# Down-projection of a fused transformer step: eight block products per weight tile pair against seven, in two passes

## The edit

The four sample tiles are computed as seven block products (in the manner of Strassen and Winograd) of a two by two split: tokens 0 to 255 and 256 to 511; hidden block k and hidden block k + 11; the two halves of the output columns. A first pass over the 11 pairs of hidden blocks does the three products that need no sums of weights (P1, P2, P3, of two token tiles each), and the four plain products of the prompt tile: 30 matmul instructions for a pair. A second pass over the same 11 pairs loads the weights again, VectorE makes three sums of weight blocks for each pair, and the four other products (P5, P7, P6, P4) follow: 24 matmul instructions for a pair. In the last three pairs of the second pass the order is product by product. Weights have three sets of high and low parts. GpSimd makes the low parts of all four weight units of a pair in the first pass, and of three in the second, where VectorE makes the fourth. VectorE also makes the sums of activations (`third`, `second_fourth`, `first_of`) and their low parts. The banks are combined after each pass by ScalarE copies, VectorE and GpSimd; in the second pass GpSimd has six steps of this between its weight units (`merged`), and VectorE four (`context_out`). The convolution of the last hidden block works in SBUF in place of PSUM. Stores are issued by SyncE in place of ScalarE.

```diff
@@ -51,9 +51,16 @@
 C_UP = C_OUT + 8
 N_PLAIN = 2
 C_WIN = C_UP + 2 * N_PLAIN
+KH = NF // 2
+N_DOWN = 2 * KH
 H_DOWN = HX + C_WIN + 7 * (NF - N_PLAIN)
 L_DOWN = C_WIN + 6 * (NF - N_PLAIN)
-N_DOWN = NF
+S_DOWN = 2 * M_PAIRS + 2 * (NF - N_PLAIN)
+T_DOWN = S_DOWN + 4 * KH
+P_DOWN = 2 * M_PAIRS + 2 + 2 * (NF - N_PLAIN)
+E_DOWN = M_PAIRS + 2 * N_PLAIN + NF - N_PLAIN
+N_LAST = 3
+W_SETS = 3
...
-DOWN_BANK = {(0, 0): ("PA", 0), (1, 0): ("PA", 1), (2, 0): ("PA", 2), (3, 0): ("PA", 3), (4, 0): ("PJ", 0),
-             (0, 1): ("PJ", 1), (1, 1): ("PJ", 2), (2, 1): ("PJ", 3), (3, 1): ("PA", 0), (4, 1): ("PA", 1)}
+D_BANK = {"P1": (("PJ", 2), ("PJ", 3)), "P2": (("PA", 0), ("PA", 1)), "P3": (("PA", 2), ("PA", 3)), "C": (("PJ", 1), ("PJ", 0)),
+          "P5": (("PJ", 2), ("PJ", 3)), "P7": (("PA", 0), ("PA", 1)), "P6": (("PA", 2), ("PA", 3)), "P4": (("PJ", 1), ("PJ", 0))}
...
+            def down_low(n, units, ready):
+                pool.wait_ge(hi_done, H_DOWN + ready)
+                val = d_raw[n % 2] if n < KH else d_val[n % W_SETS]
+                pool.tensor_tensor(d_lo[n % W_SETS][:, units, :], val[:, units, :], d_hi[n % W_SETS][:, units, :].bitcast(F32),
+                                   ALU.subtract).then_inc(lo_done, 1)
+            pool.wait_ge(lo_done, L_DOWN)
+            for n in range(KH):
+                down_low(n, slice(0, 2), 2 * n + 1)
+                down_low(n, slice(2, 4), 2 * n + 2)
+            def merged(i, step):
+                if step == 0:
+                    pool.wait_ge(ev_set, E_DOWN + 4)
+                    pool.tensor_tensor(as_rows(ev2[:, i, :]), as_rows(ev2[:, i, :]), kept(0, i), ALU.add).then_inc(pooled_set, 1)
+                elif step == 1:
+                    pool.wait_ge(gates_in, 32)
+                    pool.wait_ge(pooled_set, P_DOWN + 3 * i + 1)
+                    pool.tensor_tensor(ev2[:, i, :], ev2[:, i, :], g2_rows[:, 0, 0:BANK], ALU.mult).then_inc(pooled_set, 1)
+                else:
+                    pool.wait_ge(pooled_set, P_DOWN + 3 * i + 2)
+                    pool.tensor_tensor(x2[:, i, 0:BANK], x2[:, i, 0:BANK], ev2[:, i, :], ALU.add).then_inc(pooled_set, 1)
+            for k in range(KH):
+                n = KH + k
+                pool.wait_ge(sum_set, T_DOWN + 3 * k + 2)
+                down_low(n, slice(0, 2), 2 * n + 1)
+                pool.wait_ge(sum_set, T_DOWN + 3 * k + 3)
+                down_low(n, slice(2, 3), 2 * n + 2)
+                if 1 <= k < 7:
+                    merged((k - 1) // 3, (k - 1) % 3)
...
-            for n in range(N_DOWN):
-                c, q = n // 11, n % 11
-                pe.wait_ge(lo_done, L_DOWN + n + 1)
-                if c == 0:
-                    pe.wait_ge(actlo_set, 2 * q + 2)
-                slot = n % 2 ^ 1
-                w_hi, w_lo = (wide(w) for w in ((whi[:, slot, :, :], wlo[:, slot, :, :]) if n else (first_hi, first_lo)))
-                for t in range(NT) if n else (4, 0, 1, 2, 3):
-                    if n == 0:
-                        pe.wait_ge(add_set, ADDED[("U3", "C21", "C12", "C11", "U2")[t], NF - 1])
-                    if n == 11 and t >= 3:
-                        pe.wait_ge(y_set, t - 2)
-                    for k in range(2):
-                        a_hi, a_lo = (x.unsqueeze(1) for x in (act_high(2 * q + k), act_low(2 * q + k)))
-                        mm = token_major(DOWN_BANK[t, c], a_hi, a_lo, 0, t, w_hi[:, k, :], w_lo[:, k, :],
-                                         q == 0 and k == 0, q == 10 and k == 1)
-                    if q == 10:
-                        mm.then_inc(dn_done, 1)
-                if q != 10:
-                    mm.then_inc(dn_ps, 1)
+            def down(out, x_hi, x_lo, n, unit, start, stop):
+                w_hi, w_lo = d_hi[n % W_SETS][:, unit, :], d_lo[n % W_SETS][:, unit, :]
+                pe.matmul(out, x_hi, w_hi, start=start, stop=False)
+                pe.matmul(out, x_hi, w_lo, start=False, stop=False)
+                return pe.matmul(out, x_lo, w_hi, start=False, stop=stop)
...
+            for n in range(KH):
+                slot, last = n % W_SETS, n == KH - 1
+                t_hi, t_lo = c_hi[slot][:, 0, :], c_lo[slot][:, 0, :]
+                s_hi4, s_lo4 = c_hi[slot][:, 1, :], c_lo[slot][:, 1, :]
+                pe.wait_ge(lo_done, L_DOWN + 2 * n + 1)
+                pe.wait_ge(actlo_set, PART_LOW["rows", n])
+                if n == 0:
+                    pe.wait_ge(prod_set, NF - 1)
+                for i in range(2):
+                    mm = down(d_bank("P1", i), tile_of(a_hi[slot][:, 0, :], i), tile_of(a_lo[slot][:, 0, :], i), n, 0, n == 0, last)
+                if last:
+                    mm.then_inc(dn_done, 1)
+                pe.wait_ge(actlo_set, PART_LOW["last", n])
+                if n == 0:
+                    pe.wait_ge(add_set, ADDED["U2", NF - 1])
+                for c in range(2):
+                    mm = down(d_bank("C", c), tile_of(t_hi, 0), tile_of(t_lo, 0), n, c, n == 0, False)
+                mm.then_inc(dn_ps, 1)
+                pe.wait_ge(lo_done, L_DOWN + 2 * n + 2)
+                if n == 0:
+                    pe.wait_ge(add_set, ADDED["C21", NF - 1])
+                for i in range(2):
+                    mm = down(d_bank("P2", i), tile_of(a_hi[slot][:, 1, :], i), tile_of(a_lo[slot][:, 1, :], i), n, 2, n == 0, last)
+                if last:
+                    mm.then_inc(dn_done, 1)
+                mm = down(d_bank("C", 0), tile_of(t_hi, 1), tile_of(t_lo, 1), n, 2, False, last)
+                if last:
+                    mm.then_inc(dn_done, 1)
+                pe.wait_ge(actlo_set, PART_LOW["fourth", n])
+                if n == 0:
+                    pe.wait_ge(add_set, ADDED["C11", NF - 1])
+                for i in range(2):
+                    mm = down(d_bank("P3", i), tile_of(s_hi4, i), tile_of(s_lo4, i), n, 3, n == 0, last)
+                if last:
+                    mm.then_inc(dn_done, 1)
+                mm = down(d_bank("C", 1), tile_of(t_hi, 1), tile_of(t_lo, 1), n, 3, False, last)
+                mm.then_inc(dn_ps, 1)
+            def sum_part(name, k):
+                row = k if name in ("P5", "P7") else k + KH
+                cols = slice(0, 2 * P) if name in ("P5", "P6") else slice(2 * P, 4 * P)
+                hi = (e_hi if name in ("P5", "P6") else s_hi)[k][:, 0 if name in ("P5", "P7") else 1, :]
+                return hi, prod_lo[:, row, cols]
+            def sum_product(name, k, i):
+                hi, lo = sum_part(name, k)
+                return down(d_bank(name, i), tile_of(hi, i), tile_of(lo, i), KH + k, D_UNIT[name], k == 0, k == KH - 1)
+            def sum_ready(name, k):
+                n = KH + k
+                if name == "P4":
+                    pe.wait_ge(actlo_set, PART_LOW["weight", k])
+                else:
+                    pe.wait_ge(lo_done, L_DOWN + 2 * n + (2 if name == "P6" else 1))
+                if name in ("P5", "P6"):
+                    pe.wait_ge(actlo_set, PART_LOW["early", k])
+                else:
+                    pe.wait_ge(actlo_set, PART_LOW["sums", k])
+            for k in range(KH - N_LAST):
+                for p, name in enumerate(("P5", "P7", "P6", "P4")):
+                    sum_ready(name, k)
+                    if k == 0:
+                        pe.wait_ge(ev_set, E_DOWN + {"P5": 2, "P7": 4, "P6": 7, "P4": 8}[name])
+                    for i in range(2):
+                        mm = sum_product(name, k, i)
+                    if p % 2:
+                        mm.then_inc(dn_ps, 1)
+            for name in D_LAST:
+                for i in range(2):
+                    for k in range(KH - N_LAST, KH):
+                        if i == 0:
+                            sum_ready(name, k)
+                        mm = sum_product(name, k, i)
+                    mm.then_inc(dn_done, 1)
...
+            def down_high(n, h):
+                units = slice(2 * h, 2 * h + 2)
+                if n < KH:
+                    act.wait_ge(raw_in[n % 2 ^ 1], raw_down(n))
+                else:
+                    act.wait_ge(sum_set, T_DOWN + 3 * (n - KH) + (3 if h else 1))
+                if n == 0:
+                    product_done("P5", NF - 1)
+                elif n == 1:
+                    product_done("P7", NF - 1)
+                elif n == 2:
+                    product_done("P2", NF - 1)
+                else:
+                    act.wait_ge(dn_ps, 2 * (n - W_SETS) + h + 1)
+                val = d_raw[n % 2] if n < KH else d_val[n % W_SETS]
+                act.activation(d_hi[n % W_SETS][:, units, :], val[:, units, :], ACT.Copy).then_inc(hi_done, 1)
...
+            near_, far_ = slice(0, 2 * P), slice(2 * P, 4 * P)
+            def third(k):
+                dve.wait_ge(prod_set, k + 1)
+                dve.tensor_tensor(prod[:, k, far_], prod[:, k, near_], prod[:, k, far_], ALU.subtract).then_inc(sum_set, 1)
+            def second_fourth(k):
```

(217 more changed lines are left out.)

166 lines of the change are left out of this document (96 added, 70 removed).

## What the kernel has to compute

```python
def conv_ffn(h, w_up, w_conv, b_conv, w_down):
    u = h @ w_up                                  # 1024 -> 2 * 2816
    u = conv1d(u, w_conv) + b_conv                # three taps along the tokens, per channel
    a, g = jnp.split(u, 2, axis=-1)
    return (a * jax.nn.silu(g)) @ w_down          # 2816 -> 1024

x = x + gt2 * conv_ffn(h2, w_up, w_conv, b_conv, w_down)
```

## Baseline

| what | value |
|---|---|
| time, median of 3 runs | 971.25 us (970.98 to 972.01) |
| span of the profiled execution | 968.6 us |
| PE busy | 952.3 us (98%), 7513 matmuls |
| DVE busy | 603.2 us (62%) |
| POOL busy | 503.9 us (52%) |
| ACT busy | 434.7 us (45%) |
| chain that ended last | PE 87%, DVE 5%, SP queue 2%, issue 2% |
| granted TensorE clock | 9 tenths or more in all 40 slices |
| last matmul of the down-projection starts | 964.30 us |

### Profiler output for the unedited kernel

How to read it: one execution, slowest core, us unless ns; L and a number is a source line. 1 busy time by engine, 2 the same in 40 slices (tenths; PEclk the granted TensorE clock), 3 DMA queues, 4 the chain that set the end, 5 groups by cost and what they waited for, 6 DMA issues and landing times.

```text
span 968.6 us, 18808 instructions
## 1 busy us (share of the span) xinstructions
PE 952.3 (98%) x7513; PEld 866.9 (89%) x7513; DVE 603.2 (62%) x1087; ACT 434.7 (45%) x683; POOL 503.9 (52%) x361
## 2 busy tenths in 40 slices
PE   6999999999999999999999999999999999999998
PEld 5799899977888899999987999999999999888886
DVE  6508359963575769434937998777777778903002
ACT  5244165523766564342404465555555556511110
POOL 1386723323332317772724378888888885433331
PEclk9999999999999999999999999999999999999999
DMA  9896222126011133888641313222222222322331
GB/s 335 270 157 97 78 76 55 58 77 185 23 30 38 45 86 100 265 251 296 236 152 44 88 45 87 88 86 84 82 83 82 83 83 72 121 81 82 105 107 55
DMA packets 127826, 108.20 MB, mean 112 GB/s; under 512 B 8342, under 2 KB 104571, under 8 KB 127483
## 3 DMA queue, kind: packets, MB, share of 16 engines
q1 hardware_dynamic: 122728, 99.81, 34.1%
q0 software_dynamic: 1696, 3.25, 2.3%
q10 hardware_dynamic: 3315, 3.94, 1.1%
HBM read 101.45 MB, written 4.47 MB: 109 GB/s over the span
## 4 chain that ended last, share of the span: by engine, by line
PE 87%; DVE 5%; SPq 2%; issue 2%; POOL 1%; ACT 1%; DMA 1%; DVEq 0%; POOLq 0%; ACTq 0%
PE PA L1649 6%; PE PA L1647 6%; PE PA L1648 6%; PE PJ L923 6%; PE PJ L928 5%; PE PJ L924 5%; PE PA L1533 3%; PE PA L1535 3%; PE PA L1534 3%; PE PJ L1533 3%; PE PJ L1535 3%; PE PJ L1534 3%; PE PJ L1441 2%; PE PA L1367 2%; PE PJ L1442 2%
## 5 line engine op out<-in xcount | busy, mean ns | idle before, releaser
L713 POOL TENSOR_TENSOR wlo<-wraw,whi 128x1024 fp32r<-128x1024 f32 x53 | 133.1, 2513 | 257.4 <-ACT whi L1704 167.4
L923 PE MATMUL PJ<-h_hi,whi 128*128 128x320 f32 x336 | 104.8, 320 | 0.1
L924 PE MATMUL PJ<-h_lo,whi 128*128 128x320 f32 x336 | 101.1, 309 | 0.0
L928 PE MATMUL PJ<-h_hi,wlo 128*128 128x320 f32 x336 | 76.5, 309 | 0.0
L1704 ACT ACTIVATE whi<-wraw 128x1024 fp32r<-128x1024 f32 x39 | 41.0, 1052 | 71.8 <-PE PJ L928 23.2
L923 PEld LDWEIGHTS PJ<-h_hi,whi 128*128 128x128 f32 x336 | 63.0, 188 | 5.8 <-issue 3.6
L2220 ACT ACTIVATE whi<-wraw 128x1024 fp32r<-128x1024 f32 x21 | 22.3, 1060 | 98.6 <-PE PA L1535 51.6
L924 PEld LDWEIGHTS PJ<-h_lo,whi 128*128 128x128 f32 x336 | 63.1, 188 | 0.0
L880 POOL TENSOR_TENSOR behind<-behind_val,behind 128x512 fp32r<-128x512 f32 x40 | 52.0, 1301 | 19.0 <-ACT behind L2199 19.0
L1649 PE MATMUL PA<-h_hi,behind 128*128 128x320 f32 x192 | 59.3, 309 | 0.0
L928 PEld LDWEIGHTS PJ<-h_hi,wlo 128*128 128x128 f32 x336 | 56.1, 188 | 0.0
(11 more groups left out here) (593 smaller groups left out, 3234.3 us busy)
## 6 DMA issues: line engine op xcount, KB each, us to landing
wraw<-in_w_in_dram SPq DMA_DIRECT2D x72, 256.0 KB, 3.2
ada_rest<-in_w_ada_dram SPq DMA_DIRECT2D x32, 512.0 KB, 6.1
wraw<-in_w_up_dram SPq DMA_DIRECT2D x48, 256.0 KB, 3.8
wraw<-in_w_down_dram SPq DMA_DIRECT2D x42, 256.0 KB, 3.0
raw_even<-in_w_up_dram SPq DMA_DIRECT2D x40, 256.0 KB, 3.6
ada<-in_w_ada_dram SPq DMA_DIRECT2D x16, 512.0 KB, 7.5
out_dram<-x ACTq DMA_DIRECT2D x10, 256.0 KB, 2.1
x_rows<-in_x_sample_dram SPq DMA_DIRECT2D x2, 1024.0 KB, 6.5
```

What stands on the lines that cost most here:

```text
L713: pool.tensor_tensor(wlo[:, slot, 0:k, :], wraw[:, slot, 0:k, :], whi[:, slot, 0:k, :].bitcast(F32), ALU.subtract).then_inc(lo_done, done)
L923: pe.matmul(out, whi[:, slot, w0 + k, :], hi(k)[:, tok], start=start and k == k0, stop=False)
L924: pe.matmul(out, whi[:, slot, w0 + k, :], lo(k)[:, tok], start=False, stop=False)
L928: mm = pe.matmul(out, wlo[:, slot, w0 + k, :], hi(k)[:, tok], start=False, stop=stop and k == k1 - 1)
```

## On the chip

Change in run time: +4.9%.

The changed kernel takes 1018.93 us (median, 1018.06 to 1019.15) against 971.28 us: the ratio is 1.0487, with a 95% interval of 1.0472 to 1.0502. It is 4.9% slower, 47.6 us.

A forecast was written before the change was run, and what follows sets the result against it. VectorE and GpSimd, slowing each other in SBUF operations, were expected to replace TensorE as the limit. Saving 14.7 us but adding 4 + 5 + 15 + 4 + 2 us gave 987 us, range 960 to 1000.

The forecast's parts named there:

- 30 us of costs: Whole change: added work, mostly on VectorE and GpSimd, costs 30 us against 14.7 us saved on TensorE.
- 66 matmuls fewer save 14.7 us: Down-projection: going from 660 to 594 matmuls at 0.222 us each saves 14.7 us if TensorE never waits.
- VectorE loses time to GpSimd in such operations: Operations with all operands in SBUF: VectorE loses about three quarters of GpSimd's working time.
- three quarters of GpSimd's time: From one stretch before the change: eleven low parts took VectorE 4.6 us extra while GpSimd worked 6.0 us.
- The 3.6 us that the prediction has for VectorE: First-pass pair: VectorE's 2,560 columns in eight operations take about 3.6 us, scaled from 0.73 us.
- The start and the first pass: Down-projection: about 4 us ahead of the third pair, plus 5 us over the first pass.
- 7.2: First-pass pair: 3.6 us of VectorE plus 0.75 x 4.8 of GpSimd give 7.2 us, against TensorE's 6.7.
- The second pass, its merging steps and the last weight set: Second pass: 15 us over its pairs, 4 for GpSimd's six merging steps, 2 for the last weight set.
- the 6.8 predicted: Second-pass pair: VectorE's about 4.0 us and GpSimd's 3.7 us give 6.8 us, against TensorE's 5.3.
- the sum had 4: Second pass: GpSimd's six merging steps of 1.29 us each, not all counting, add 4 us.
- The strongest way to the other side: VectorE and GpSimd slow each other little, TensorE stays the limit: about 963 us; chance of faster 0.34.

## Afterwards

### Why the prediction was wrong in size and right in direction and main mechanism

The kernel took 1018.9 us in place of 971.3. The main cause of the loss: in the changed down-projection VectorE, in operations with two inputs in SBUF, stands still while GpSimd reads SBUF, and so the two engines' work adds up to more than TensorE's. With each of GpSimd's subtractions for the low parts of the down-projection's weights replaced by two fills with zeros, which only write, and nothing else changed, the kernel took 970.0 us. With three fills, which keep GpSimd busy for longer than the subtractions, it took 975.0. The Trainium skill (SBUF — State Buffer, "Who interferes with whom") states that a VectorE instruction with two SBUF inputs contends with a GpSimd instruction that reads SBUF, not with one that only writes it. The same page of the Trainium skill ("Summary: rules for kernel authors") says that in this case the second one to issue fully blocks until the first finishes. The traces here agree: a sum of 256 columns took 2.02 us in the mean beside subtractions and 0.43 beside fills, and one that started 0.07 us behind a subtraction of about 2.46 us took 2.60.

The prediction was 987 us, within 960 to 1000: 14.7 us saved, and 30 us of costs. The costs measured 63.7 us. Step by step:

- **TensorE limits the kernel before, and 66 matmuls fewer save 14.7 us.** Right: at full clock the saving is 15.4 us (150.0 us of matmuls before; 593 steps of 0.227 us after).
- **VectorE loses time to GpSimd in such operations.** Right, and the main cause. The prediction took three quarters of GpSimd's time as lost, from one stretch. In a pair of hidden blocks in the first pass VectorE's operations need about 3.5 us (so many where GpSimd is idle), the pair took 7.84, and GpSimd worked for 4.92: nine tenths were lost. (The 3.6 us that the prediction has for VectorE agree with this, but the scaling that it names gives less: 2,560 columns at 0.73 us for 640 are 2.9 us.)
- **The start and the first pass cost 4 + 5 = 9 us.** Too small: the first pass began 1.7 us later than the down-projection did before, and its 330 matmuls took 93.7 us (816.00 to 909.69) where 330 x 0.227 is 74.9, so 18.8 us more: 20.5 us in all. Of the 18.8 us, 10.3 lie ahead of the third pair (at 839.97 us), the wait for it alone being 7.4 us, and 8.4 in the nine pairs from there on, which took 7.84 us each, not 7.2. With the fills in this pass alone the time fell by 22.8 us, and the wait ahead of the third pair to 1.8 us.
- **The second pass, its merging steps and the last weight set cost 15 + 4 + 2 = 21 us.** Too small: until the last set was there, at 991.87 us, TensorE had done 198 of the 264 matmuls, which needs 44.9 us, in 82.2: a loss of 37.2 us, and 1.6 more behind it. A pair without a merging step repeated after 7.0 us, close to the 6.8 predicted. Three things were mis-sized. First, the merging: five pairs took 8.1 to 8.8 us, 8.0 more in all than five at 7.03, where the sum had 4; in four of them VectorE too had a step of combining banks (1.77 us, such as the one at 926.44 us, beside GpSimd), and the sum had no term for these. Second, the change of pass, which had no term either: TensorE waited 3.5 us there, since the copies of the banks stood in ScalarE's queue behind a part of the new weights. Third, the end: with three pairs done product by product, TensorE can start only three matmuls on each set that arrives, so it waited 3.0, 5.5 and 5.4 us there, with 42 matmuls (9.5 us) that would have filled the waits if each pair were finished before the next. The third alone was not worth much: with one pair in this order in place of three, the last matmul came 8.9 us sooner and the kernel took 1017.1 us, as the final sums then lay open.
- **What the sum did not have.** First, TensorE's clock: after its longer waits the granted clock was at the lower level, 1.2 of 2.4 GHz, for some stretches (0.62 of full speed in the mean from 980 to 1000 us), and some 60 matmuls started 0.40 us apart in the mean, 44 of them about 0.43: 10.3 us over 0.227 each, contained in the losses above. Second, the end: from the last matmul's start to the end of the span are 8.7 us in place of 4.3, so 4.4 us, as the last sums on VectorE and GpSimd are longer.
- **The strongest way to the other side was 963 us, if the two engines slowed each other little.** With the slowing by the subtractions taken away by fills the kernel took 970.0 us, no faster than before (ratio 0.9993, 0.9983 to 1.0003). The matmuls' saving was used up there by pauses (8.8 us), starts further apart after them, mostly at the lower clock (3.8 us), and the longer end (3.4 us). So even without the main cause this form of the change gains nothing.

The direction and the limiting engine were right; the failed step is the sum of the costs, 30 us against 63.7. The start and the first pass measured 20.5 us for 9, the second pass with its merging steps and last sets 38.8 for 21, and the final sums 4.4 where the prediction had nothing. It priced the limiting engines pair by pair, and left out VectorE's own steps of combining, what TensorE does after a wait, and what an order of work does with a late operand.

### What to carry to other kernels

Before giving VectorE and GpSimd more work to save matmuls, add their times up wherever both read SBUF with two-input operations, and compare the sum with TensorE's time for the same stretch; here 3.5 + 4.9 us for a pair against 6.8, and the pair took 7.84. An operation of VectorE with an input in PSUM stays out of this sum (the 21 of one such form kept their 0.69 us beside GpSimd). If TensorE will wait at all, count also the matmuls that start further apart behind each long wait, mostly at the lower clock (10.3 us here) and the matmuls that an order of work holds back behind the last operand. Fills in place of a subtraction, with all waits kept, tell contention from plain workload, if one run has enough of them to keep the engine busy for as long as before.

### What the runs showed of the hardware that was not expected

The standstill of one engine beside the other goes both ways, by who starts first; one place shows GpSimd as the one that waits. VectorE's operation with a scalar, on SBUF alone, is in it as well: it started 0.07 us ahead of GpSimd and kept its 0.89 us, while GpSimd took 5.77 us for two subtractions that take 4.92 elsewhere. Behind it VectorE's product of 512 columns waited (0.69 us in the run with fills). VectorE, then GpSimd, in the changed kernel:

```profile
831.50 0.89 DVE L3135 SCALAR_TENSOR_TENSOR u_all<-u_all,vec 128x641 f32<-128x641 f32 x1
832.49 2.65 DVE L3148 TENSOR_TENSOR prod<-u_all,cg 128x512 f32<-128x512 f32 x1
```

```profile
831.57 5.77 POOL L983 TENSOR_TENSOR d_lo<-d_raw,d_hi 128x1024 fp32r<-128x1024 f32 x2 [8.35 <-ACT d_hi L2413]
```

An operation of VectorE with one of its inputs in PSUM is not in it. The product of 512 columns above has one input in PSUM for all blocks but the last: it ran 21 times, beside GpSimd's subtractions, in 681 to 695 ns. The change put this input into SBUF for the last block, and there it took 2.65 us. Rows at the start of the down-projection have both kinds beside one GpSimd row (`prod<-PJ,cg` has an input in PSUM, and the sum behind it, which takes 0.41 alone, has none):

```profile
812.91 0.69 DVE L3148 TENSOR_TENSOR prod<-PJ,cg 128x512 f32<-128x512 f32 x1
813.52 0.28 DVE L3149 TENSOR_TENSOR prod<-PJ,cg 128x128 f32<-128x128 f32 x1
813.71 1.58 DVE L3230 TENSOR_TENSOR prod<-prod 128x256 f32<-128x256 f32 x1
```

```profile
810.23 4.78 POOL L983 TENSOR_TENSOR d_lo<-d_raw,d_hi 128x1024 fp32r<-128x1024 f32 x2 [0.86 <-ACT d_hi L2413]
```

The lower clock comes with the longer waits. After the wait of 7.4 us the matmuls started 0.43 us apart, where 0.23 is usual (TensorE, in the changed kernel); the waits of about 1 us between the later pairs of the first pass were not followed by it:

```profile
839.97 0.76 PE L1784 MATMUL PJ<-d_hi,a_hi 128*128 128x512 f32 x1 [7.37 <-DVE a_lo L3257]
840.53 0.63 PE L1785 MATMUL PJ<-d_lo,a_hi 128*128 128x512 f32 x1
840.96 0.63 PE L1786 MATMUL PJ<-d_hi,a_lo 128*128 128x512 f32 x1
```
